# Six buffers for rounded halves of expert weights and a ring of 16 raw halves, in place of four and 18

**Profiler page.** The page is one execution under the profiler, slowest core; times in us unless marked ns, Lnnn a source line. Parts: engine busy times, 40 slices in busy tenths (PEclk is TensorE's granted clock), DMA queues, the critical chain, the costliest instruction groups (busy, mean ns, idle before and its releaser), DMA issues.

```text
span 1417.6 us, 14872 instructions
## 1 busy us (share of the span) xinstructions
PE 1261.1 (89%) x5499; PEld 841.7 (59%) x5499; DVE 735.1 (52%) x988; ACT 477.1 (34%) x649; POOL 393.0 (28%) x489
## 2 busy tenths in 40 slices
PE   4999988999789998999996389999899989999980
PEld 4444447768578765888885356666545655456530
DVE  5699999738432133243444735665305644046503
ACT  3210021335332253244322125545215543145313
POOL 6087878999000000000000002222113211132110
PEclk8999997899899999999998589999999999999995
DMA  9100410332240130001005857999999999899956
GB/s 307 40 1 0 148 60 1 104 104 90 89 168 1 60 135 0 30 31 58 32 31 219 330 193 288 353 384 393 405 382 375 389 399 401 334 379 401 397 203 255
DMA packets 68234, 282.37 MB, mean 199 GB/s; under 512 B 12320, under 2 KB 20592, under 8 KB 43584
## 3 DMA queue, kind: packets, MB, share of 16 engines
q1 hardware_dynamic: 56256, 259.82, 47.0%
q0 software_dynamic: 8384, 17.21, 5.0%
q10 hardware_dynamic: 3520, 4.36, 0.8%
HBM read 260.91 MB, written 29.88 MB: 205 GB/s over the span
## 4 chain that ended last, share of the span: by engine, by line
PE 72%; DMA 10%; SPq 6%; DVE 5%; ACT 3%; issue 3%; POOL 0%; ACTq 0%; POOLq 0%; DVEq 0%
PE bank L690 10%; PE bank L691 10%; PE bank L692 10%; DMA raw<-moe_w 7%; PE bank L560 6%; SPq L1077 6%; PE bank L914 5%; PE bank L514 4%; PE bank L943 4%; PE bank L646 4%; PE bank L570 4%; PE bank L907 3%; PE bank L734 2%; PE bank L770 2%; PE bank L590 1%
## 5 line engine op out<-in xcount | busy, mean ns | idle before, releaser
L1698 DVE TENSOR_TENSOR raw_lo<-raw,whi 128x2048 fp32r<-128x2048 f32 x78 | 176.2, 2287 | 99.7 <-ACT whi L1636 99.5
L1296 POOL DMA_INDIRECT h_rows<-yb,rows_of_block x34 | 60.1, 1768 | 425.9 <-ACT yb L1616 425.9
L1695 DVE SCALAR_TENSOR_TENSOR yT<-conv_in,taps,yT 128x1024 f32<-128x1024 f32 x120 | 165.6, 1380 | 4.4
L1636 ACT ACTIVATE whi<-raw 128x2048 fp32r<-128x2048 f32 x78 | 144.7, 1906 | 29.2 <-DMA raw<-moe_w 29.2
L914 PE MATMUL bank<-raw,xw 128*64 128x512 f32 x576 | 130.8, 596 | 0.0
L560 PE MATMUL bank<-xT,slab 128*128 128x512 f32 x256 | 112.4, 602 | 2.2 <-ACTq L1389 2.2
L1695 DVE SCALAR_TENSOR_TENSOR hid<-hid,gate_of_row,bank 64x512 f32<-64x512 f32 (+1 forms) x34 | 25.1, 739 | 150.5 <-PE bank L692 60.6
L1270 POOL MEMSET upper<- 128x128 f32 x1 | 0.2, 205 | 342.1 <-PE bank L692 342.1
L1615 ACT ACTIVATE yb<-bank 64x512 f32<-64x512 f32 (+1 forms) x34 | 20.2, 594 | 212.9 <-PE bank L943 147.4
L1290 POOL DMA_INDIRECT xg<-xn_rows,rows_of_block x34 | 64.8, 1905 | 97.1 <-DVE rows_of_block L1692 66.3
L690 PE MATMUL bank<-whi,xw_hi 128*128 128x512 f32 x208 | 84.3, 405 | 6.6 <-issue 6.6
(11 more groups left out here) (331 smaller groups left out, 2543.8 us busy)
## 6 DMA issues: line engine op xcount, KB each, us to landing
raw<-moe_w SPq DMA_DIRECT2D x192, 1024.0 KB, 24.3
h<-x SPq DMA_DIRECT2D x16, 512.0 KB, 6.8
slab<-w_in SPq DMA_DIRECT2D x3, 2048.0 KB, 14.2
slab<-xk_w SPq DMA_DIRECT2D x2, 2048.0 KB, 10.3
slab<-xv_w SPq DMA_DIRECT2D x2, 2048.0 KB, 9.9
slab<-w_out SPq DMA_DIRECT2D x2, 2048.0 KB, 8.7
w_rows<-xq_w SPq DMA_DIRECT2D x8, 512.0 KB, 3.5
h_rows<-h SPq DMA_DIRECT2D x8, 512.0 KB, 2.8
```

The costliest lines, as they stand in the source:

```text
L1636: nc.scalar.activation(whi[to % NHIGH][:], raw[piece % NRAW][:], ACT.Copy)\
L1695: return V.scalar_tensor_tensor(out=out, in0=a, scalar=s, in1=b, op0=op0, op1=op1)
L1698: return V.tensor_tensor(out, a, b, op)
```

**Starting point.**

| | before |
|---|---|
| median of 3 runs | 1421.18 us (1416.4 to 1421.39) |
| profiled execution, its own time | 1419.33 us |
| its span | 1417.6 us |
| PE, DVE, ACT, POOL busy | 1261.1, 735.1, 477.1, 393.0 us |
| raw<-moe_w, the expert halves | x192, 1024.0 KB each, 24.3 us from issue to landing |
| whi<-raw (ScalarE) | x78, mean 1906 ns |
| raw_lo<-raw,whi (VectorE) | x78, mean 2287 ns |

**Task.**

```python
def expert_block(args):
    xblk, e = args
    hid = jax.nn.silu(xblk @ w1[e]) * (xblk @ w3[e])
    return hid @ w2[e]

yb = lax.map(expert_block, (xb, block_expert))
y = yb.reshape(cap, d) * slot_gate[:, None].astype(yb.dtype)
out = jnp.zeros((t + 1, d), y.dtype).at[slot_tok].add(y)[:t]
```

**Modification.** Two 8 KB buffers (at 176 and 184 KB) go from the ring of raw halves to the rounded halves. NRAW is then 16 and NHIGH 6, and with them what is computed from both: the piece whose user frees a buffer (`n - NRAW`), the pairs of halves that share a semaphore, and `parted_behind`, where the bound `split_steps[g - NHIGH // 2]` becomes one split step looser. The wait that guards the two places (`sel_used`, 2) moves from the load to the rounding.

```diff
     HALF = KD // 2
-    RAW_AT = (128, 136, 144, 152, 96, 104, 112, 120, 0, 8, 16, 24, 48, 56, 64, 72, 176, 184)
-    HIGH_AT = (32, 40, 160, 168)
+    RAW_AT = (128, 136, 144, 152, 96, 104, 112, 120, 0, 8, 16, 24, 48, 56, 64, 72)
+    HIGH_AT = (32, 40, 160, 168, 176, 184)
     NRAW, NHIGH = len(RAW_AT), len(HIGH_AT)
@@ SyncE, loads of the halves
                         full(sp, ("h2T", NT - 1, 1))
                         sp.wait_ge(nf.scaled, NT)
-                    if RAW_AT[n] == 176:
-                        sp.wait_ge(sel_used, 2)
                 else:
                     sp.wait_ge(*freed_by(n - NRAW))
@@ ScalarE, weights_high
                         elif HIGH_AT[to] == 160:
                             act.wait_ge(slots_ready, 4)
+                        elif HIGH_AT[to] == 176:
+                            act.wait_ge(sel_used, 2)
                         act.wait_ge(raw_in[piece % NRAW // 2], 32 * (piece // NRAW + 1))
```

**After the run.** Change in run time: +0.38%.

The changed kernel takes 1424.24 us (median of 12 runs, 1418.64 to 1429.15), the kernel before 1419.38 us beside it (12 runs, 1414.29 to 1421.41). The ratio is 1.0038, with a 95% interval of 1.0024 to 1.0051: slower by about 5.4 us, some 40% of the 13 us over 1421 that were forecast.

The account below looks back on a forecast made before the run. The prediction took the expert part to alternate between TensorE and the transfers. From 1421 us it added 16 us for three earlier pauses and took off 3 us for earlier rounding: 1434 us, in 1422 to 1443.

Parts of the forecast that it names:

- a shorter ring: Expert part: taking two 1024 KB halves off the raw buffers makes transfers pause sooner; 16 us in all.
- The size of one turn: Expert part: each time the raw buffers are full, transfers pause 5.3 us sooner, 2.10 MB at 396 GB/s.
- the count of turns: Expert part: raw buffers fill three times, ahead of waits for landings at 978, 1161 and 1339 us; 3 x 5.3 = 16 us.
- TensorE's five waits for the low hidden values: Expert part: 17.8 us in all, behind remainders whose data had just landed, so earlier rounding can't remove them.
- a share of 0.86 from 1220 us: Expert part: one of three stretches where transfers fall behind ahead of a TensorE wait, to grow by 5.3 us.
- The rounding: Expert part: second up halves rounded three steps ahead instead of two, with no work added; gives back 2 to 3 us.

**Why the prediction was wrong.**

**What was right.** The change was forecast to cost time on balance, by a shorter ring. It costs 5.4 us (ratio 1.0038, 1.0024 to 1.0051), and a kernel with the ring cut to 16 and everything else as before costs the same: 1423.51 against 1417.37 us (1.0046, 1.0032 to 1.0060). The size of one turn (the time that the loads lose once, when the ring is full) was about right too. It was put at 5.3 us, two halves, together 2.10 MB, at 396 GB/s; counted from the first product of the expert part, the last landing came 4.8 us later in the changed kernel, and in a ring of 14 the start cost 10 us, about 5 us for each pair of buffers. The runs do not show that it is the transfer time of two halves that sets this size: in the changed kernel the loads 16 to 27 were issued 7 to 14 us later, by the length of TensorE's steps, and the lag of the landings settled at some 4 us.

**What failed: the count of turns.** The forecast took three places where the loads pause for want of free buffers (from 860, near 1060 and near 1230 us of the span), charged each with the full 5.3 us, came to 16 us, and let a wait of TensorE grow by as much each time. Only the first place costs. With the waits of a ring of 16 put on the loads 16 to 45 alone, the ring left at 18, the kernel took 1423.9 us against 1417.37 us (1.0040): the whole cost. With the same waits on all loads from 46 on, and the start left free, it took 1418.1 us (1.0009, 0.9995 to 1.0024): 0.7 us, and at most 3.4 us by the interval, where two turns were to cost 10.6 us; and that though loads there were issued some 20 us later. TensorE's five waits for the low hidden values, behind which the forecast saw the landings, grew by 3.6 us in all in the changed kernel, and not by 16.

**The main cause.** The loss is made at the start of the expert part, where the loads follow TensorE's steps, each freed buffer is filled at once, and all 16 DMA engines run dry between loads: in the kernel before no packet was in flight for 14.3 of the first 90 us after the first product. There, two buffers fewer put each load behind a later step of TensorE, and once the transfers are saturated (from some 75 us after the first product, without a dip below 14 packets until the first pause) they carry a lag to the end: 4.1 to 5.8 us at the last pair of halves in the three kernels that pay the full cost. There TensorE waits for a landing again (1.4 us for the last pair but one in the kernel before), and the last products follow it. In the saturated part some of the DMA engines fall behind the others and have a backlog that the pauses do not quite use up. Of the pair of halves 128 and 129 the first share landed at 1168.3 us and the last at 1193.0 us. During the pause near 1230 us the DMA share fell to 0.53 before and 0.51 after, with 8 packets in flight: eight DMA engines worked on. The time follows the lagging ones, and they hardly noticed a load issued 20 us later, since they had older ones to finish. It was close: with the loads from 46 on held back, the increments of a pair lay 24.7 us apart ahead of the second pause and 4.3 us behind it.

**How the rows misled.** The forecast read a share of 0.86 from 1220 us as a pause of all transfers, which a shorter ring would begin 5.3 us sooner. It was half of the DMA engines idle for part of the stretch, and they were not the ones that set a landing. The changed kernel showed it in one row: the same 0.86 and 319 GB/s with two buffers fewer. A share is a mean over 16 engines; whether a pause costs depends on the slowest of them. The time from issue to landing pointed to a queue in the profile before: 24.3 us in the median for the halves, where one takes each engine 2.5 us (8 packets of 0.309 us) and one landed every 3.00 us. So in the median some eight halves were under way (an estimate: 24.3 us over 3.00 us), and a pause in the issue of loads was not yet one of the transfers.

**The bound of the argument.** The turns are real where the lagging engines run dry as well. With a ring of 14 no packet was in flight at 1077 us and near 1262 us, and the pauses then added some 3 and 4 us to the 10 us of the start (in the median lag of the landings 10.5, 13.5 and 17.2 us ahead of the pauses, between them and behind them): 1434.42 against 1417.37 us (1.0127, 1.0105 to 1.0149). Three turns of 5.3 us for each pair of buffers would have been over 30 us.

**Why DMA engines lag.** The token rows make the lag. With nearly all of the 4096-byte rows left out of the gathers and the adds, the pair of halves 128 and 129 landed within 4.3 us in place of 24.8, a half came every 2.50 us in place of 3.00, a pause left no engine busy, and the kernel took 1388.2 us against 1419.06 us (one run each), with no wait of TensorE for a weight. Which engines carry the rows, and why about half of them lag, the runs do not show. Of the 34 blocks 18 have 64 rows, and a block's rows without a token are left out, so rows are more often in partitions 0 to 63. The Trainium skill (DMA: Bandwidth & Descriptors, "The descriptor swizzle") describes for a transfer of 1 MiB to 128 partitions issued from GpSimd that DMA engines 0 to 7 write partitions 0 to 63 and engines 8 to 15 the others. If the gathers and adds of rows followed that rule too, the surplus would fall on eight engines, which is the number that the traces show busy in the pause near 1230 us; the link was not tried.

**The rounding.** The forecast gave 2 to 3 us back for rounding three steps ahead. No run shows such a gain: the ring of 16 alone cost a ratio of 1.0046 and the whole change 1.0038, which is 1 us less, with intervals of about 2 us to either side. So the times alone do not rule out 2 us. TensorE's waits for the low hidden values were 17.8 us before, 21.4 us after and 20.3 us with the ring of 16 alone. The reason given, that these waits stand behind remainders whose data had just landed, holds. In the kernel before, the chain of waits goes on from the landing at 1012.2 us over the rounding and the remainders to the low hidden values:

```profile
1012.28 1.92 ACT whi L1636
1014.22 2.46 DVE raw_lo L1698 x2
...
1018.63 0.69 DVE hidT_lo L1698
```

And without the token rows, where the halves landed in time, these waits are gone, with four rounded buffers and the old order.

**What to carry to other kernels.**

When a ring of buffers is cut, charge the cost where the transfers run dry on every DMA engine, as at a start that follows the compute steps, and not at each dip of the DMA share. Before counting a dip, compare the time from issue to landing with the time that one transfer takes, and look at how far apart the increments of one load's semaphore lie: a spread of many transfers means that some engines have a backlog, and a later issue costs little as long as the delay is shorter than the spread (here some 21 us, against 21.5 and 24.7 us). And small row transfers can be worth more than their bytes suggest: here, without most of 17 MB in 282 MB, a half landed every 2.50 us in place of 3.00, and the kernel was some 30 us faster.

**What the runs showed of the hardware.**

- In saturated stretches a load of 1024 KB took each DMA engine 8 packets of 0.309 us; 418 and 419 GB/s were moved with nearly no token rows beside the loads, 384 to 406 GB/s with them (DMA share 1.02 in all of these).
- The increments of one pair of loads lay up to 27.4 us apart in the kernel before, and 3.0 to 5.3 us with nearly no token rows (halves 32 to 191). At the pause near 1230 us 8 packets were in flight, and for the pairs from half 106 to 147 the widest gap lies between the 16th and the 17th of the 32 increments, so eight engines were behind there. After each pause the spread was smaller, and it grew again.
- Issuing a load is not free under a backlog: from 780 us on SyncE's issue instructions took 0.68 us in the median and 9.05 us at most in the kernel before, and 0.34 and 2.08 us with nearly no token rows; in the kernel before they stand in the chain of waits with 1.5 to 8.8 us each ahead of every one of the three landings. The load of half 127 was issued at 1156.2 us, though its buffer was free at 1147.5 us.
